# Gate computation placed between the projections, and the head norm of the mLSTM tiles split in two halves

## The chip, the cores and the metric

One Trainium2 chip, all 8 cores, each working on one sequence of the batch with no exchange between them. The metric is the device time in microseconds of the slowest core. The engines of a core are called PE (TensorE), DVE (VectorE), ACT (ScalarE), POOL (GpSimd) and SP (SyncE).

## The reference

One decoder layer, batch 8, 4096 tokens, width 1024. A normalised input is projected to 8192 columns; one branch is a dilated window attention, the other an mLSTM. The part that the change touches is the mLSTM branch:

```python
xc = jax.nn.silu(_causal_conv(x_m, conv_w, conv_b))
qm = xc @ w_qm;  km = xc @ w_km * (M_HEAD_DIM ** -0.5);  vm = x_m @ w_vm      # per head, 256 x 256
gates = concat(qm, km, vm) @ w_if + b_if
log_i = gates[..., :M_HEADS]
log_f = jax.nn.log_sigmoid(gates[..., M_HEADS:])
hm = _mlstm_chunkwise(qm, km, vm, log_i, log_f)        # chunks of 128 tokens, state carried along
hm = jax.nn.sigmoid(o_m) * hm
hm = _layer_norm(hm) * mh_norm_w                       # over the 256 columns of each head
hm = hm + skip_m * xc
y_m = (hm * jax.nn.silu(z_m)) @ w_pm
```

## The kernel before

Each core works through 8 blocks of 512 tokens. A block is a fixed sequence of phases with a barrier of all engines between them: rotary q/k and v projections and attention (phase ABC), the mLSTM branch (phase DE, lines 787 to 1004), and the gates of the merge, the output projections and the final norm (phase FG). All instructions are written out by a Python program; `Sched` keeps for each named buffer its last writer and its readers and adds the semaphore waits. Every engine executes its own list in the order in which the program emits it, so the order of the source is the order of each queue.

Weights are streamed: 21 chunks of 1 MB a block go through the two slots of `wst`, and the next-but-one chunk is asked for when a chunk is done (`w_done`). Projections take the next of six PSUM banks, PB0 to PB5, from `rot()` (line 499); 116 banks are taken in a block. A projection of 512 columns is 8 matmuls of 128 x 512 (a chunk of work below).

Phase DE in the order of the source:

- XM (lines 818 to 834): eight projections of x_m, j = 0 to 7. For each, ACT copies PSUM to `xmT` (line 825), DVE makes four passes of the convolution into `cacc`, ACT takes the Silu into `xcT` (line 833).
- ZM (835 to 843): eight projections of z_m; ACT takes the Silu of each into `zmT`.
- OM (844 to 852): eight projections of o_m; ACT takes the Sigmoid into `om`.
- q/k (855 to 865): sixteen projections of xcT with the resident weights `wq_b` and `wk_b`, two matmuls each; ACT evicts them to `qmT` and `kmT`.
- The gates (871 to 903). PE multiplies xcT and xmT by `AB` (the product of the head weights and w_if) for all four tiles of 128 tokens, 64 matmuls with 8 columns, into PB3. DVE adds the bias (`gsb4`), ACT takes Exp and Ln (`ge4`, `gn4`), PE forms cumulative and total sums in fp32 from `gn4`, DVE makes `gv4`, PE transposes it, DVE takes the maximum, PE spreads it (`mx16`), DVE runs a short chain over four tiles (`gp4`, `gM4`, `mp4`, `gx4`), and ACT takes one Exp of `gx4`. All of it uses bank PB3.
- Four tiles t (995 to 1001), with the three functions `e_pre` (907), `e_state` (939) and `e_h2` (967). `e_pre(t)` makes v and k (matmuls with `wv_b`, `wk_b` into PB4 and PB5; ACT evicts to `vt`, which needs gx4, and `kt`) and the masked product `smT`. `e_state(t)` scales the state (`Cb`, ACT), updates it (`Cst`, DVE) and makes the output `hg` (PE, then five small DVE steps for each head). `e_h2(t)` is the head norm: DVE statistics of hg, ACT Sqrt, DVE reciprocal and `nmr`, ACT `hn`, PE transposes hn eight times into `ptA`, and for each j ACT makes `e1` (skip times xcT) and DVE makes `e2` and `yminT`. The order is e_pre(0), e_state(0), and then for each t: e_pre(t+1), e_state(t+1), e_h2(t).

In the profile both e1 and e2 are called `e`, numbered buffers lose their number, and PB0 to PB2 are `ps_s`, PB3 to PB5 `pb`. The order that matters around the change:

```python
for t in range(4):
    if t < 3:
        e_pre(t + 1)
        e_state(t + 1)
    e_h2(t)
```

Of the kernel before, what the change touches and what calls it, by code (L numbers as in the profile page):

```python
# [20 lines left out]
P = 128  # L21
# [204 lines left out]
def build_nc(S_LEN=4096, dbg=False):  # L226
# [45 lines left out]
    with ExitStack() as st:  # L272
# [272 lines left out]
        for a in range(NBLK):  # L545
# [261 lines left out]
            hn = A.alloc("hn", [P, D], BF16)  # L807
# [5 lines left out]
            e1 = [A.alloc("e1_0", [P, 128], F32), A.alloc("e1_1", [P, 128], F32)]  # L813
            e2 = [A.alloc("e2_0", [P, 128], F32), A.alloc("e2_1", [P, 128], F32)]
            if a == 0:
                print('phase DE end', A.off)
            cp("pool", xmT[:, :, 0:3], halo[:, :, 0:3], ["halo"], ["xm_halo"])
            for c in range(2):
                w, wn = w_cur(a, CK_XM0 + c)
                for jj in range(4):  # L820
                    j = c * 4 + jj
                    bi = jj % 2
                    ps, psn = rot()
                    proj_feat(ps, psn, w, wn, jj * 128)
# [9 lines left out]
                w_done()
            for c in range(2):
                w, wn = w_cur(a, CK_ZM0 + c)
                for jj in range(4):
# [4 lines left out]
                    act(zmT[:, j, :], ps, AF.Silu, [psn], [("zmT", j)])
                w_done()
            for c in range(2):
# [6 lines left out]
                w_done()  # L851
            xc_all = [("xcT", j) for j in range(8)]
# [17 lines left out]

            ptBf = ptB[:].bitcast(F32)
            for c in range(4):
                tokc = slice(c * P, (c + 1) * P)
                tokxc = slice(3 + c * P, 3 + (c + 1) * P)
                for j in range(8):
                    mm(PB[3][:, c * 8:(c + 1) * 8], xcT[:, j, tokc], AB[:, j, :], j == 0, False, [("xcT", j), "AB"], ["PB3"], inc=False)
                for j in range(8):
                    mm(PB[3][:, c * 8:(c + 1) * 8], xmT[:, j, tokxc], AB[:, 8 + j, :], False, j == 7, [("xmT", j), "AB"], ["PB3"], inc=(j == 7))
            g4 = gsb4[:].rearrange("p (c g) -> p c g", g=8)
            tt("dve", g4, PB[3][:, 0:32].rearrange("p (c g) -> p c g", g=8), bif_bc[:].unsqueeze(1).to_broadcast([P, 4, 8]),  # L880
               ALU.add, ["PB3", "bif_bc"], ["gsb4"])
            act(ge4[:].rearrange("p (c h) -> p c h", h=4), g4[:, :, 4:8], AF.Exp, ["gsb4"], ["ge4"], scale=-1.0)
            act(gn4[:], ge4[:], AF.Ln, ["ge4", "cols"], ["gn4"], bias=one_col)
            for c in range(4):
                mm(PB[3][:, 32 + c * 4:36 + c * 4], tri_f, gn4[:, c * 4:(c + 1) * 4], True, True, ["cmat", "gn4"], ["PB3"])
                mm(PB[3][:, 48 + c * 4:52 + c * 4], ones_f, gn4[:, c * 4:(c + 1) * 4], True, True, ["cmat", "gn4"], ["PB3"])
            tt("dve", gv4[:].rearrange("p (c h) -> p c h", h=4), g4[:, :, 0:4], PB[3][:, 32:48].rearrange("p (c h) -> p c h", h=4),
               ALU.add, ["gsb4", "PB3"], ["gv4"])
            tr(PB[3][0:16, 128:256], gv4[:], ident_f, ["gv4", "cmat"], ["PB3"])
            S.op("dve", lambda e, o=mx16[0:16, 0:1], i=PB[3][0:16, 128:256]: e.reduce_max(o, i, axis=AX.X), reads=["PB3"], writes=["mx16"])  # L890
            ts("dve", mx16[0:16, 16:32], ident_f[0:16, 0:16], mx16[0:16, 0:1], None, ALU.mult, None, ["mx16", "cmat"], ["mxd16"])
            mm(PB[3][:, 64:80], ones_f[0:16, :], mx16[0:16, 16:32], True, True, ["cmat", "mxd16"], ["PB3"])
            cp("dve", gp4[:], PB[3][:, 32:80], ["PB3"], ["gp4"])
            if a > 0:
                cp("dve", mp4[:, 0:4], mp4[:, 16:20], ["mp4"], ["mp4"])
            for c in range(4):
                tt("dve", gM4[:, c * 4:(c + 1) * 4], mp4[:, c * 4:(c + 1) * 4], gp4[:, 32 + c * 4:36 + c * 4], ALU.max, ["mp4", "gp4"], ["gM4"])
                tt("dve", mp4[:, (c + 1) * 4:(c + 2) * 4], gM4[:, c * 4:(c + 1) * 4], gp4[:, 16 + c * 4:20 + c * 4], ALU.subtract,
                   ["gM4", "gp4", "mp4"], ["mp4"])
            tt("dve", gx4[:, 0:16], mp4[:, 0:16], gM4[:], ALU.subtract, ["mp4", "gM4"], ["gx4a"])  # L900
            tt("dve", gx4[:, 16:32], gv4[:], gM4[:], ALU.subtract, ["gv4", "gM4"], ["gx4b"])
            tt("dve", gx4[:, 32:48], gp4[:, 0:16], gM4[:], ALU.subtract, ["gp4", "gM4"], ["gx4c"])
            act(gx4[:], gx4[:], AF.Exp, ["gx4a", "gx4b", "gx4c"], ["gx4"])
            if a == 0:
                dump("gx4", gx4[:], ["gx4"], [P, 48])
# [61 lines left out]
            def e_h2(t):  # L967
# [29 lines left out]
            for t in range(4):  # L997
# [3 lines left out]
                e_h2(t)  # L1001
# [180 lines left out]
```

How the kernel before makes its waits and increments, by code:

```python
            def run(eng, e):  # L153
                for fn, waits, inc in self.ops[e]:
                    emb = None
                    if EMBED and fn is not None and waits and e == "pe":
                        emb = waits[-1]
                        waits = waits[:-1]
                    for k, v in waits:
                        eng.wait_ge(sems[k], v)
                    if fn is None:
                        continue
                    ins = fn(eng)
                    if emb is not None:
                        ins._wait_ge(sems[emb[0]], emb[1])
                    if inc is not None:
                        ins.then_inc(sems[inc], 16 if isinstance(inc, tuple) else 1)
```

## Time and profile before

| | us |
|---|---|
| median of 2 runs | 3983.71 (3980.53 to 3986.88) |
| the profiled execution, its time | 3974.6 |
| its span on the slowest core | 3973.0 (cores: 3932.8 to 3973.0) |
| PE busy | 2394.4 (60%) |
| DVE busy | 1845.6 (46%) |
| ACT busy | 1433.2 (36%) |

The profile is that of one execution, on the slowest core. Its times are microseconds from the first instruction of the core. The eight blocks begin their phase DE every 441 to 468 us. Matmul ends are modelled.

### The profile page before, as it was taken

To read this page: it belongs to the slowest core of one execution; us is meant where nothing else is said; L and a number is where in the kernel's file an instruction comes from. 1 tells how busy PE (TensorE), PEld (TensorE's weight loads), DVE (VectorE), ACT (ScalarE), POOL (GpSimd) and SP (SyncE) were. 2 spreads that over 40 slices of the span, in tenths; PEclk is the share of its full clock that TensorE was granted. 3 is DMA by queue.
4 is the path that set the end of the run, shared out by engine and by line. 5 is a ranking of instruction groups with operands and counts; after the bars stand their busy time and mean duration, and the time that the engine had idled before them with its cause. 6 is when DMAs were issued, how large, how long until landed. Compare 5 with 4: busy or idle time off the path is not lost.

```text
span 3973.0 us, 44660 instructions; the slowest of 8 cores (3932.8 to 3973.0 us)
## 1 busy us (share of the span) xinstructions
PE 2394.4 (60%) x13392; PEld 1347.1 (34%) x13528; DVE 1845.6 (46%) x4314; ACT 1433.2 (36%) x2443; POOL 53.5 (1%) x132
## 2 busy tenths in 40 slices
PE   3304674577566674576556674776656774666746
PEld 3203432243323532244323532344322542235322
DVE  0001635564446634565445625365335735356354
ACT  0002443334423544344433543334433443235341
POOL 1000000000000000000000000000000000000000
PEclk9856685887578776887678785887767885776757
DMA  9992110311032011311022010320122110320102
GB/s 171 127 111 70 54 64 32 127 64 51 14 117 94 14 64 43 117 64 39 26 106 96 22 64 3 136 85 22 43 85 85 54 64 1 117 89 17 64 22 96
DMA packets 77307, 271.62 MB, mean 68 GB/s; under 512 B 9232, under 2 KB 35984, under 8 KB 55568
## 3 DMA queue, kind: packets, MB, share of 16 engines
q1 hardware_dynamic: 52336, 244.27, 17.5%
q0 software_dynamic: 24736, 24.48, 5.8%
q8 instruction: 115, 1.88, 0.2%
q14 instruction: 120, 0.98, 0.1%
HBM read 276.43 MB, written 38.80 MB: 79 GB/s over the span
## 4 chain that ended last, share of the span: by engine, by line
PE 40%; DVE 22%; ACT 14%; issue 14%; DMA 7%; another core or an unknown queue 1%; DVEq 1%; ACTq 0%; SPq 0%; POOL 0%; POOLq 0%
PE pb L331 20%; PE ps_s L331 16%; DVE cacc L362 3%; DMA stg<-w_ada 3%; PE ptA L335 3%; ACT hT L343 3%; ACT PT L348 3%; DVE e L362 2%; DVE stat L712 2%; ACT hn L343 1%; DVE sm L353 1%; DVE t L362 1%; DVE Cst L362 1%; DMA xtn<-x 1%
## 5 line engine op out<-in xcount | busy, mean ns | idle before, releaser
L331 PE MATMUL ps_s<-hT,wst 128*128 128x512 bf16 x999 | 266.4, 422 | 95.1 <-ACT xmT L348 40.1
L331 PE MATMUL ps_s<-wst,hT 128*128 128x512 bf16 x1108 | 280.0, 401 | 64.0 <-ACT rs L343 49.4
L331 PE MATMUL pb<-wst,hT 128*128 128x512 bf16 x1140 | 279.6, 395 | 38.1 <-ACT rs L343 37.1
L353 DVE TENSOR_TENSOR sm<-ps_s,mg 128x640 f32<-128x640 f32 (+4 forms) x384 | 215.8, 618 | 173.6 <-PE ps_s L331 165.4
L331 PE MATMUL pb<-hT,wst 128*128 128x512 bf16 x1001 | 255.1, 411 | 63.7 <-ACT xmT L348 33.6
L331 PE MATMUL pb<-V,PT 128*128 128x128 bf16 x1344 | 144.3, 282 | 237.9 <-ACT PT L348 237.2
L343 ACT ACTIVATE Pb<-sm,stat 128x1536 bf16<-128x1536 f32 (+4 forms) x128 | 181.3, 1416 | 223.8 <-DVE stat L357 223.6
L343 ACT ACT_TABLE_LOAD x66 | 84.7, 1283 | 452.1 <-DVE mv_n L521 96.4
L331 PEld LDWEIGHTS pb<-V,PT 128*128 128x128 bf16 x1344 | 117.4, 128 | 266.4 <-issue 266.2
L712 DVE TENSOR_REDUCE stat<-sm 128x1 f32<-128x1536 f32 (+4 forms) x128 | 198.8, 1553 | 13.5 <-DVE sm L353 0.5
L335 PE MATMUL ptA<-ident_b,hn 128*128 128x128 bf16 x256 | 47.6, 288 | 248.8 <-ACT hn L343 238.2
L331 PEld LDWEIGHTS ps_s<-hT,wst 128*128 128x128 bf16 x1032 | 106.5, 105 | 244.1 <-issue 154.1
L331 PEld LDWEIGHTS ps_s<-wst,hT 128*128 128x128 bf16 x1144 | 117.2, 105 | 190.9 <-issue 89.5
L331 PEld LDWEIGHTS pb<-hT,wst 128*128 128x128 bf16 x1016 | 103.9, 104 | 210.6 <-issue 119.7
L331 PEld LDWEIGHTS pb<-wst,hT 128*128 128x128 bf16 x1160 | 118.3, 105 | 166.4 <-issue 62.6
L331 PE MATMUL ps_s<-KT,QT 128*128 128x128 bf16 x1344 | 162.4, 285 | 11.5 <-DVE sm L353 9.6
L519 DVE BATCH_NORM_STATS2 bn_n<-xtn 128x6 f32<-128x512 f32 x56 | 38.3, 684 | 266.5 <-DMA xtn<-x 263.2
L362 DVE SCALAR_TENSOR_TENSOR cacc<-xmT,convw,cacc 128x512 f32<-128x512 bf16 x192 | 144.3, 752 | 20.4 <-DVE cacc L357 0.5
L348 ACT COPY PT<-ptA 128x1024 bf16<-128x1024 bf16 (+1 forms) x128 | 127.1, 993 | 38.8 <-PE ptA L335 31.1
L331 PEld LDWEIGHTS ps_s<-KT,QT 128*128 128x128 bf16 x1344 | 134.2, 129 | 17.7 <-issue 15.2
L335 PE MATMUL ptA<-ident_b,Pb 128*128 128x128 bf16 x992 | 115.5, 285 | 31.8 <-ACT Pb L343 31.8
L362 DVE SCALAR_TENSOR_TENSOR e<-ptA,mhw,e 128x128 f32<-128x128 bf16 x256 | 88.7, 347 | 93.1 <-ACT e L989 93.1
(203 smaller groups left out, 4166.2 us busy)
## 6 DMA issues: line engine op xcount, KB each, us to landing
wst<-wbf SPq DMA_DIRECT2D x168, 1024.0 KB, 4.8
wbf<-w_in POOLq DMA_DIRECT2D x16, 1024.0 KB, 86.4
xr<-x SPq DMA_DIRECT2D x32, 512.0 KB, 5.3
y<-xr SPq DMA_DIRECT2D x32, 512.0 KB, 2.6
xtn<-x SPq DMA_DIRECT2D x28, 512.0 KB, 7.6
stg<-w_ada SPq DMA_DIRECT2D x6, 2048.0 KB, 39.8
wbf<-w_pm POOLq DMA_DIRECT2D x2, 1024.0 KB, 65.8
wbf<-w_out POOLq DMA_DIRECT2D x2, 1024.0 KB, 49.8
```

Of the source, the lines that this page charges most:

```text
L331: S.op("pe", lambda e: e.matmul(out, lhsT, rhs, start=start, stop=stop), reads=reads, writes=writes, inc=inc)
L335: S.op("pe", lambda e: e.transpose(out, in_, ident), reads=reads, writes=writes, inc=inc)
L343: S.op("act", lambda e: e.activation(out, in_, func, scale=scale, **kw), reads=reads, writes=writes)
L348: S.op("act", lambda e: e.copy(out, in_), reads=reads, writes=writes)
L353: S.op(eng, lambda e: e.tensor_tensor(out, a, b, op), reads=reads, writes=writes)
L362: S.op("dve", lambda e: e.scalar_tensor_tensor(out, a, s, b, op0, op1), reads=reads, writes=writes)
L519: S.op("dve", lambda e, o=bn[:, t, hf, :], i=xs[:, hf * 512:(hf + 1) * 512]: e.bn_stats(o, i), reads=[xn], writes=[("bn", t)])
L712: S.op("dve", lambda e, o=stat[:, 16 + ub:17 + ub], i=sm[ub][:, 0:ncol]: e.reduce_max(o, i, axis=AX.X), reads=smr, writes=[("stat0", ub)])
```

## The change

Two edits in phase DE. No arithmetic is changed.

First, the gate computation is cut into four functions that are called between the projections: `g_stage1` (the 64 matmuls, the bias, Exp, Ln) after XM, `g_stage2` (the sums from gn4, gv4, a first part of gp4) after ZM, `g_stage3` (transpose and maximum) after the first half of OM, `g_stage4` (the spread maximum, the rest of gp4, the chain over the tiles and the Exp of gx4) after OM and ahead of q/k. Second, `e_h2` is split into `e_h2a` (statistics to hn) and `e_h2b` (transposes, e1, e2, yminT), and e_h2b runs one tile later; hn gets two buffers for this, and e1 and e2 use the storage of the convolution buffers `cacc`.

```diff
-            hn = A.alloc("hn", [P, D], BF16)
+            hn = [A.alloc("hn0", [P, D], BF16), A.alloc("hn1", [P, D], BF16)]
-            e1 = [A.alloc("e1_0", [P, 128], F32), A.alloc("e1_1", [P, 128], F32)]
-            e2 = [A.alloc("e2_0", [P, 128], F32), A.alloc("e2_1", [P, 128], F32)]
+            e1 = [cacc[0][:, 0:128], cacc[0][:, 128:256]]
+            e2 = [cacc[1][:, 0:128], cacc[1][:, 128:256]]
+            def g_stage1():
+                for c in range(4):
+                    for j in range(8):
+                        mm(PB[3][:, c * 8:(c + 1) * 8], xcT[:, j, tokc], AB[:, j, :], ...)
+                    for j in range(8):
+                        mm(PB[3][:, c * 8:(c + 1) * 8], xmT[:, j, tokxc], AB[:, 8 + j, :], ...)
+                tt("dve", g4, ...); act(ge4, ..., AF.Exp); act(gn4[:], ge4[:], AF.Ln, ...)
+            def g_stage2():
+                for c in range(4):
+                    mm(PB[3][:, 32 + c * 4:36 + c * 4], tri_f, gn4[:, c * 4:(c + 1) * 4], ...)
+                    mm(PB[3][:, 48 + c * 4:52 + c * 4], ones_f, gn4[:, c * 4:(c + 1) * 4], ...)
+                tt("dve", gv4, ...)
+                cp("dve", gp4[:, 0:32], PB[3][:, 32:64], ["PB3"], ["gp4"])
+            def g_stage3():
+                tr(PB[3][0:16, 128:256], gv4[:], ident_f, ["gv4", "cmat"], ["PB3"])
+                (reduce_max and the diagonal, on DVE)
+            def g_stage4():
+                mm(PB[3][:, 64:80], ones_f[0:16, :], mx16[0:16, 16:32], True, True, ["cmat", "mxd16"], ["PB3"])
+                cp("dve", gp4[:, 32:48], PB[3][:, 64:80], ["PB3", "gp4"], ["gp4"])
+                (the chain gM4, mp4 over four tiles and gx4, on DVE)
+                act(gx4[:], gx4[:], AF.Exp, ["gx4a", "gx4b", "gx4c"], ["gx4"])
             for c in range(2):
                 w, wn = w_cur(a, CK_XM0 + c)
...
+            g_stage1()
             for c in range(2):
                 w, wn = w_cur(a, CK_ZM0 + c)
...
+            g_stage2()
             for c in range(2):
                 w, wn = w_cur(a, CK_OM0 + c)
...
                 w_done()
+                if c == 0:
+                    g_stage3()
+            g_stage4()
             (q/k projections; the old gate block behind them is removed)
...
             e_pre(0)
             e_state(0)
             for t in range(4):
                 if t < 3:
                     e_pre(t + 1)
                     e_state(t + 1)
-                e_h2(t)
+                e_h2a(t)
+                if t > 0:
+                    e_h2b(t - 1)
+            e_h2b(3)
```

## Rows read from the trace of the kernel before

**Rows 1.** The page, busy us, share of the span and instructions of each engine.

```profile
PE 2394.4 (60%) x13392; PEld 1347.1 (34%) x13528; DVE 1845.6 (46%) x4314; ACT 1433.2 (36%) x2443; POOL 53.5 (1%) x132
```

**Rows 2.** Windows of the fifth block: stretch, its length, busy us, PEclk, DMA, GB/s.

```profile
2296.00:2338.00 42.00, 29.31 (x109) 11.52 (x112) 21.92 (x32) 11.99 (x20) 3.55 (x9) 0.85 0.21 75
...
2377.00:2481.00 104.00, 42.54 (x200) 21.89 (x200) 61.72 (x223) 43.17 (x93) 0.00 (x0) 0.55 0.00 1
```

**Rows 3.** Waits of the whole execution: who for whom, us, times, longest.

```profile
PE ptA L335 <- ACT hn L343: 238.2, 32, 10.2
...
ACT gx L343 <- DVE gx L353: 70.8, 8, 9.1
```

**Rows 4.** Timeline, XM and ZM, fifth block: start, us, engine, operation [idle before].

```profile
2311.43 3.62 PE L331 MATMUL pb<-hT,wst 128*128 128x512 bf16 x16
2315.83 1.89 PE L331 MATMUL pb<-hT,wst 128*128 128x512 bf16 x8 [0.79 <-ACT xmT L348]
...
2336.74 0.72 ACT L343 ACTIVATE xcT<-cacc,convb 128x512 bf16<-128x512 f32 x1 [3.25 <-DVE cacc L362]
...
2338.09 3.61 PE L331 MATMUL pb<-hT,wst 128*128 128x512 bf16 x16 [2.57 <-ACT zmT L343]
```

**Rows 5.** Timeline of the same block, q/k projections, gates and the first tile.

```profile
2355.36 0.59 PE L331 MATMUL ps_s<-xcT,wq_b 128*128 128x512 bf16 x2
...
2356.11 0.58 ACT L348 CAST qmT<-ps_s 128x512 bf16<-128x512 f32 x1
...
2363.21 0.34 PE L331 MATMUL pb<-AB,xcT 128*128 128x8 bf16 x8 [0.79 <-ACT kmT L865]
2363.26 0.79 ACT L865 ACTIVATE kmT<-pb 128x512 bf16<-128x512 f32 x1
...
2364.62 0.34 PE L331 MATMUL pb<-AB,xmT 128*128 128x8 bf16 x8
...
2365.34 1.28 ACT L343 ACT_TABLE_LOAD   x1 [1.29 <-DVE gsb L353]
...
2367.50 3.55 PE L331 MATMUL pb<-gn,cmat 128*128 128x4 f32 x16 [2.54 <-ACT gn L343]
...
2372.70 0.57 PE L331 MATMUL pb<-mx,cmat 16*128 16x16 f32 x2 [0.86 <-DVE mx L357]
...
2376.34 0.24 ACT L343 ACTIVATE gx<-gx 128x48 f32<-128x48 f32 x1 [9.10 <-DVE gx L353]
2376.68 1.57 ACT L922 ACTIVATE vt<-pb,gx 128x256 bf16<-128x256 f32 x4
...
2377.67 1.87 PE L331 MATMUL pb<-wk_b,xcT 128*128 128x256 bf16 x8 [2.57 <-ACT vt L922]
```

**Rows 6.** Timeline of PE at the start of phase FG, same block.

```profile
2481.52 7.52 PE L331 MATMUL ps_s<-hT,wst 128*128 128x512 bf16 x23 [6.16 <-DVE yminT L353]
2488.88 5.34 PE L331 MATMUL pb<-hT,wst 128*128 128x512 bf16 x24
2494.06 5.34 PE L331 MATMUL ps_s<-hT,wst 128*128 128x512 bf16 x23
```

**Rows 7.** Timeline of PE, the gn matmuls of the sixth block.

```profile
2826.44 2.41 PE L331 MATMUL pb<-gn,cmat 128*128 128x4 f32 x16 [2.54 <-ACT gn L343]
```

**Rows 8.** Timeline of the fifth block, head norm of tile 0 and tile 2.

```profile
2411.33 1.84 PE L335 MATMUL ptA<-ident_b,hn 128*128 128x128 bf16 x8 [7.78 <-ACT hn L343]
...
2412.57 0.68 ACT L989 ACTIVATE e<-xcT,skipc 128x128 f32<-128x128 bf16 x2
...
2412.97 1.91 PE L331 MATMUL pb<-wv_b,xmT 128*128 128x256 bf16 x8
2413.35 0.35 DVE L362 SCALAR_TENSOR_TENSOR e<-ptA,mhw,e 128x128 f32<-128x128 bf16 x1 [2.86 <-ACT e L989]
...
2417.40 1.55 ACT L922 ACTIVATE vt<-pb,gx 128x256 bf16<-128x256 f32 x4
...
2431.70 0.48 DVE L362 SCALAR_TENSOR_TENSOR hg<-ps_s,dcol,om 128x256 f32<-128x256 f32 x1
```

More of the change, by code:

```diff
@@ new lines, in g_stage1 @@
+            def g_stage1():
+                for c in range(4):
+                    tokc = slice(c * P, (c + 1) * P)
+                    tokxc = slice(3 + c * P, 3 + (c + 1) * P)
+                    for j in range(8):
+                        mm(PB[3][:, c * 8:(c + 1) * 8], xcT[:, j, tokc], AB[:, j, :], j == 0, False, [("xcT", j), "AB"], ["PB3"], inc=False)
+                    for j in range(8):
+                        mm(PB[3][:, c * 8:(c + 1) * 8], xmT[:, j, tokxc], AB[:, 8 + j, :], False, j == 7, [("xmT", j), "AB"], ["PB3"], inc=(j == 7))
+                tt("dve", g4, PB[3][:, 0:32].rearrange("p (c g) -> p c g", g=8), bif_bc[:].unsqueeze(1).to_broadcast([P, 4, 8]),
+                   ALU.add, ["PB3", "bif_bc"], ["gsb4"])
+                act(ge4[:].rearrange("p (c h) -> p c h", h=4), g4[:, :, 4:8], AF.Exp, ["gsb4"], ["ge4"], scale=-1.0)
+                act(gn4[:], ge4[:], AF.Ln, ["ge4", "cols"], ["gn4"], bias=one_col)
@@ new lines, in g_stage3 @@
+            def g_stage3():
+                tr(PB[3][0:16, 128:256], gv4[:], ident_f, ["gv4", "cmat"], ["PB3"])
+                S.op("dve", lambda e, o=mx16[0:16, 0:1], i=PB[3][0:16, 128:256]: e.reduce_max(o, i, axis=AX.X), reads=["PB3"], writes=["mx16"])
+                ts("dve", mx16[0:16, 16:32], ident_f[0:16, 0:16], mx16[0:16, 0:1], None, ALU.mult, None, ["mx16", "cmat"], ["mxd16"])
+            def g_stage4():
+                mm(PB[3][:, 64:80], ones_f[0:16, :], mx16[0:16, 16:32], True, True, ["cmat", "mxd16"], ["PB3"])
+                cp("dve", gp4[:, 32:48], PB[3][:, 64:80], ["PB3", "gp4"], ["gp4"])
+                if a > 0:
+                    cp("dve", mp4[:, 0:4], mp4[:, 16:20], ["mp4"], ["mp4"])
+                for c in range(4):
+                    tt("dve", gM4[:, c * 4:(c + 1) * 4], mp4[:, c * 4:(c + 1) * 4], gp4[:, 32 + c * 4:36 + c * 4], ALU.max, ["mp4", "gp4"], ["gM4"])
+                    tt("dve", mp4[:, (c + 1) * 4:(c + 2) * 4], gM4[:, c * 4:(c + 1) * 4], gp4[:, 16 + c * 4:20 + c * 4], ALU.subtract,
+                       ["gM4", "gp4", "mp4"], ["mp4"])
+                tt("dve", gx4[:, 0:16], mp4[:, 0:16], gM4[:], ALU.subtract, ["mp4", "gM4"], ["gx4a"])
+                tt("dve", gx4[:, 16:32], gv4[:], gM4[:], ALU.subtract, ["gv4", "gM4"], ["gx4b"])
+                tt("dve", gx4[:, 32:48], gp4[:, 0:16], gM4[:], ALU.subtract, ["gp4", "gM4"], ["gx4c"])
+                act(gx4[:], gx4[:], AF.Exp, ["gx4a", "gx4b", "gx4c"], ["gx4"])
+                if a == 0:
+                    dump("gx4", gx4[:], ["gx4"], [P, 48])
@@ L869, in build_nc @@
                 dump("kmT", kmT[:], [("kmT", j) for j in range(8)], [P, 8, BLK], BF16)
[L871 to L905, printed above, removed]
             def e_pre(t):
@@ L966, in e_state, with e_h2a @@
                         ALU.mult, ALU.mult, [psn, ("dcolD", h), ("om", t, h // 2)], [("hg", tb, h)])
-            def e_h2(t):
+            def e_h2a(t):
                 tb = t % 2
@@ L988, in e_h2 @@
                     bi = j % 2
-                    S.op("act", lambda e, o=e1[bi][:], i=xcT[:, j, tok], sc=skipc[:, j:j + 1]: e.activation(o, i, AF.Identity, scale=sc),
+                    S.op("act", lambda e, o=e1[bi], i=xcT[:, j, tok], sc=skipc[:, j:j + 1]: e.activation(o, i, AF.Identity, scale=sc),
                          reads=[("xcT", j), "skipc"], writes=[("e1", bi)])
-                    stt(e2[bi][:], ptA[:, j * 128:(j + 1) * 128], mhw[:, j:j + 1], e1[bi][:], ALU.mult, ALU.add,
+                    stt(e2[bi], ptA[:, j * 128:(j + 1) * 128], mhw[:, j:j + 1], e1[bi], ALU.mult, ALU.add,
                         ["ptA", "mhw", ("e1", bi)], [("e2", bi)])
-                    tt("dve", yminT[:, j, tok], e2[bi][:], zmT[:, j, tok], ALU.mult, [("e2", bi), ("zmT", j)], [("yminT", j)])
+                    tt("dve", yminT[:, j, tok], e2[bi], zmT[:, j, tok], ALU.mult, [("e2", bi), ("zmT", j)], [("yminT", j)])
             e_pre(0)
```

15 lines of the change are left out of this document (12 added, 3 removed).

## The prediction

> **What bounds the kernel now.** I read the page first. No engine is full: PE is busy for 60% of the span, DVE 46%, ACT 36% [rows 1]. So the kernel is a string of stages, each held by its own waits, and the busy shares say little. Next I took the stretches of one block, the fifth (its first xmT copy is at 2300.4 us). The windows give PE 29 of 42 us in the convolution stretch and 42.5 of 104 us in the mLSTM tiles, where the granted clock is 0.55 and DVE (61.7 us) and ACT (43.2 us) work in turns [rows 2]. The timeline then says what each stretch waits for. The eight blocks are alike: the exposed wait of the gate Exp is 8.9 us on average over the eight (70.8 us) against 9.1 in this one, and PE's wait for hn is 7.4 us on average of 32 tiles (238.2 us) [rows 3]. I therefore cost one block and take it eight times.
>
> In the convolution stretch ACT is in order: copy xmT(j), wait for the four DVE passes of the convolution (3.25 us), Silu, then copy xmT(j+1). The period is some 4.5 us, of which 3.25 are the wait for DVE [rows 4]. PE needs far less, so it runs ahead until all six PSUM banks are full. XM7, the last x_m projection, is issued at 2311.43 together with ZM0; ZM1 to ZM5 follow one at a time, each released by a bank that ACT frees; only ZM6 and ZM7 are left when the last Silu ends at 2337.46 [rows 4]. Dense projections run at 5.18 us for 24 matmuls, from 2488.88 to 2494.06, or 0.216 us each [rows 6]; so do the o_m projections, and the first q/k projection starts at 2355.36, 17.9 us after that Silu [rows 4, 5].
>
> Behind the q/k projections lies the gate chain. The last kmT copy ends at 2364.05 and the first vt starts at 2376.68: 12.6 us in which PE does only small things [rows 5].
>
> **Change, part 1: the gates move into the projections.** What it removes is that 12.6 us. What it adds, in the order of PE's queue, from the Silu end X = 2337.46:
>
> - Stage 1 needs xcT(7) and stands ahead of ZM0 in PE's queue. ZM0 to ZM5, six chunks that were done by X, now come behind it. All eight are then on the path: 64 x 0.216 = 13.8 us, where two were before. XM7 would end near 2313.2, so PE idles for 24 us.
> - The 64 xcT and xmT gate matmuls take 1.75 us in all [rows 5]. After an idle stretch PE works at the 1.2 GHz level at first: behind the 6.2 us wait at the end of the tiles, three chunks need 7.36 us where the next three need 5.18, a loss of 2.2 us [rows 6]. I charge it once. Bounds: zero if the clock rises at once, and 2.2 + 1.75 if the gate matmuls themselves run at half speed and the dense work still starts low.
> - Stage 2, after ZM: 16 fp32 records on gn take 3.55 us at the low level and 2.41 in a block where the clock was up [rows 5, 7]. Behind dense work I take 2.4.
> - The gates always use bank PB3. By the rotation (6 banks, 116 chunks a block), in every block exactly one of stages 2, 3 and 4 finds PB3 just written by the chunk ahead of it and waits for one eviction, some 0.7 us (0.58, as the qmT copy, and the hand-over) [rows 5]. Bounds 0 and 0.7.
> - o_m: 64 x 0.216 = 13.8 us. Stage 3's transpose in the middle: no row of mine has it alone; 0.4, a little under the 0.57 of the mx matmuls [rows 5]. Its DVE pieces lie beside o_m.
>
> The sum to the end of o_m is 0.1 + 1.75 + 2.2 + 13.8 + 0.7 + 2.4 + 13.8 + 0.4 = 35.2 us after X, or 2372.6, against 17.9.
>
> - Stage 4 is not hidden. ACT's queue holds the gate Exp in front of the sixteen q/k evictions. The Exp waits for the mx matmul (0.57), the DVE chain (from 2373.27 to 2376.34, 3.07) and, new, a table load, since the table of the sigmoids is in (1.28 and its issue, 1.29); 0.34 more to the next ACT instruction [rows 5]. PE fills six banks meanwhile and stops. Then come the q/k evictions, from 2356.11 to 2364.05, 7.94 us, paced by ACT in both kernels [rows 5].
> - So the first vt starts at 2372.6 + 0.57 + 3.07 + 1.29 + 0.34 + 7.94 = 2385.8. Before it is 2376.7. **Plus 9.1 us a block.** The gate chain is gone from its old place, and 17.2 us of projection time plus 4.6 us of a late ACT have come for it.
> - The other new table load (back to Silu for zmT) and the load for the first Exp delay zmT's evictions by about 4 us after stage 1; the six banks give PE 10 us of cover, so zero. Without that cover it would be 1.3 us for each.
>
> Credit: before, the first tile's wk matmuls run at the low level after the gate pauses, 8 of 256 columns in 1.87 us [rows 5]; 512 columns in 0.216 make 0.9 of it. Now they follow the q/k projections directly, which brings the first smT and Cst forward by 1.0 us, and by a little more for the matmuls on kmT and qmT behind them. Bounds 0 and 1.5. I take 1.1: **8.0 us a block.**
>
> The Trainium skill (ScalarE: Activation LUTs, sections What ACT_TABLE_LOAD costs and Rules for kernel authors) speaks against this change: it puts a switch of table set at 1283 ns plus about 1380 ns of drain and asks for grouping by set, which two extra switches a block undo. The rows show the first part and no drain: the load at 2365.34 is followed by its Exp 1.29 us later [rows 5]. By the page's 2.66 us the one exposed switch would cost 1.4 us more a block, 11 us in all. I go by the row.
>
> **Part 2: the head norm in two halves.** Before, a tile is state, bn, Sqrt, hn, eight transposes, eight e/yminT pairs. PE waits 7.8 us for hn, which is what the eye catches. But who waits for PE? ACT starts vt(2) at 2417.40, right after the last e1, though its wv matmuls ended at 2414.88; and smT, Cst and hg follow (the last hg ends 14.8 us after vt) [rows 8]. The path is ACT and DVE, in order, and the change keeps all their work. Step by step:
>
> - h2a(0) stays, h2b(0) leaves the place between hn(0) and vt(2): vt(2) starts at 2412.57 instead of 2417.40, **-4.8**.
> - In h2b(0), (1), (2) ACT's queue still has hn(t) ahead of e1(t-1), so DVE waits for hn as before. Only the last transposes drop out: PE ends them at 2413.17 and DVE's first e is at 2413.35, while ACT began its first two e1 at 2412.57 (0.68 for both), so that the first was there some 0.3 us sooner [rows 8]: 3 x -0.3 = **-0.9**. In this stage the pipelining buys nothing else.
> - At the end stands one h2b more, h2b(3). Its eight pairs take 8 x 0.66 = 5.3 us (ACT issues the last six e1, in step with DVE, between 2413.35 and 2417.40 [rows 8]). Its transposes write ptA, which h2b(2) reads to its last e; so PE starts only then: 0.1 + about 1.1 + 0.2, a hole of 1.1 us on DVE. The 1.1 is an estimate from the 1.84 us of the eight transposes [rows 8], in which PE still waits three times for a piece of hn. **+6.4.** Bounds +6.0 (fast transposes) and +7.1 (the full 1.84 us).
>
> Net **+0.65** a block, bounds 0.2 and 1.4. The renamed e1/e2 storage moves nothing: cacc is idle then. hn twice is only space. No DMA is added; the weights for OM0 are requested after ZM0 and have 7 us of ZM1 and stage 2 to land.
>
> **Sum:** (8.0 + 0.65) x 8 = 69 us. On the profiled execution that is 3973.0 to about 4042 of span (its own time was 3974.6). The median of the runs shown is 9 us higher, 3983.7, and gives **4053 us**, 1.7% slower. What a measurement of this kernel can tell from no change is about 2%, 80 us, so the likeliest case lies just inside.
>
> **Rivals.**
>
> 1. *The clock is kinder.* No loss after the idle, no PB3 wait: 8.65 - 2.2 - 0.7 = 5.75 a block, 4030 us. For it: in the convolution stretch PE waits in each period and the mean granted clock is still 0.85 [rows 2]. Against: the 24 us of idling are new. 0.14.
> 2. *The clock is harsher.* Gate matmuls low and dense work low still (+1.75), stage 2 at 3.55 (+1.15), no credit in the first tile (+1.1), long transposes (+0.75): 13.4 a block, 107 us, 4091 us. For it: in this block gn ran at the low level after only 2.5 us of waiting, and in the next at the high one [rows 5, 7]. Against: there it followed small matmuls, here it follows 14 us of dense ones. 0.28.
> 3. *PE is the bound of the tile stage, and its wait for hn vanishes.* 7.4 us for three tiles in four, 24 tiles: -179 us; with +64 from part 1, 3869 us, faster. It decides where vt(t+2) starts when its wv matmuls end, not when ACT has issued the last e1. Against: the 2.5 us between 2414.88 and 2417.40. 0.06.
> 4. *The run-ahead is not lost*, because xcT(7) comes before the banks are full. The six chunks (10.4 us) and the restart (2.2 us) fall out: 8.65 - 10.4 - 2.2 = -3.95 a block, 3952 us. Against: PE takes its queue in order, and ZM1 waits for a bank at 2315 already, 22 us before xcT(7) [rows 4]. 0.04.
>
> **Chances.** Forecast 0.48 (its own range 4038 to 4068), rival 1 0.14, rival 2 0.28, rival 3 0.06, rival 4 0.04. The range for 8 in 10 reaches from a little below rival 1 to rival 2: 4022 to 4092. Slower by over 2% (above 4063): rival 2 and a sliver of the forecast, 0.31. Faster: rival 3, 0.06. Within 2%: 0.63.
>
> **What would show it.** Right: one idle stretch of PE of about 24 us before the gate matmuls; ZM dense behind them; gate Exp with a table load of its own and an ACT wait of about 3 us before it; first vt about 85 us after the first xmT copy (before 76); tile stage from first vt to last yminT at 103 to 105 us (before 104); 16 table loads more. Wrong: a vt(2) or vt(3) that starts right at its wv matmuls' end, or ZM chunks ahead of the gates.

## The result and the profile after

The changed kernel takes 4022.97 us, the median of 11 runs (4009.19 to 4178.51). The kernel before, run beside it on the same chips, takes 3967.48, the median of 10 runs (3954.74 to 4088.25). In 5 of the 11 runs and in 2 of the 10 the cores of a die were held at a lower clock, and the ratio is taken over the others, whose medians are 4017 us (4009 to 4023) and 3961 us (3955 to 3987). It is **1.0126 (95%: 1.0097 to 1.0155)**, 50 us or 1.3% slower. That is inside the 2% of "no change", and the interval excludes a gain. The prediction said 4053 us, with a range of 4022 to 4092, and a loss of 69.

The profiled execution has a span of 4010.7 us:

```profile
span 4010.7 us, 44607 instructions; the slowest of 8 cores (3990.5 to 4010.7 us)
...
PE 2318.0 (58%) x13384; PEld 1328.8 (33%) x13528; DVE 1845.8 (46%) x4322; ACT 1460.3 (36%) x2459; POOL 53.7 (1%) x132
...
L343 ACT ACT_TABLE_LOAD x82 | 105.2, 1283 | 496.3 <-DVE mv_n L521 92.2
```

Beside [rows 1], PE is busy for 76 us less and ACT for 27 more, and the kernel is slower. ACT's share is 16 more table loads of 1.283 us (20.5 us) and small pieces. Of PE's 76 us, 27 lie between the first xmT copy and the first vt (11 of them are the gn matmuls, 3.55 in [rows 5], 1.84 below), 24 in the tiles (42.54 in [rows 2], 39.48 below, at a granted clock of 0.55 and 0.58) and 26 between and behind the phases DE. PE has the same work in both kernels, so less busy time of it says nothing here about the time of the kernel.

Where the time went, with one row for each stretch (in the first two rows means over the 8 cores and 8 blocks, in the others over the cores, us):

| | before | after | difference |
|---|---|---|---|
| first xmT copy to first vt | 77.07 | 84.24 | +7.17 |
| first vt to last yminT (the tiles) | 103.60 | 103.88 | +0.28 |
| the two, times 8 | 1445.4 | 1505.0 | +59.6 |
| seven stretches between phases DE | 1916.8 | 1909.1 | -7.7 |
| last yminT of the kernel, from the start | 3854.4 | 3907.8 | +53.4 |
| last yminT to the end | 99.0 | 96.0 | -3.0 |

The phase itself lost 7.45 us a block, nearly all of it ahead of the first vt. The fifth block again (its first xmT copy is now at 2330.7, its last Silu ends at X = 2367.78); windows with stretch, length, busy us of PE, PEld, DVE, ACT and POOL, PEclk, DMA, GB/s:

```profile
2327.00:2368.00 41.00, 16.51 (x72) 7.20 (x75) 21.93 (x32) 10.96 (x17) 3.54 (x9) 0.67 0.14 51
2368.00:2403.00 35.00, 33.81 (x204) 16.76 (x209) 1.41 (x9) 13.93 (x21) 0.00 (x0) 0.93 0.27 92
...
2415.00:2519.00 104.00, 39.48 (x204) 22.34 (x201) 61.68 (x223) 43.70 (x93) 0.00 (x0) 0.58 0.00 1
```

In the convolution stretch PE is busy for 16.5 us, where [rows 2] show 29.3; behind X it is busy for 33.8 of 35 us. The work has moved from where it was free to where it is not. The tile stretch is as in [rows 2]. PE's timeline (start, us, engine, operation, idle before) shows how:

```profile
2341.70 1.89 PE L331 MATMUL pb<-hT,wst 128*128 128x512 bf16 x8
2363.95 0.33 PE L331 MATMUL pb<-AB,xcT 128*128 128x8 bf16 x7 [20.36 <-ACT xmT L348]
2367.93 0.17 PE L331 MATMUL pb<-AB,xcT 128*128 128x8 bf16 x1 [3.65 <-ACT xcT L343]
...
2369.83 5.09 PE L331 MATMUL pb<-hT,wst 128*128 128x512 bf16 x15 [0.24 <-issue]
...
2385.12 1.84 PE L331 MATMUL pb<-gn,cmat 128*128 128x4 f32 x16
2386.82 5.34 PE L331 MATMUL ps_s<-wst,hT 128*128 128x512 bf16 x23
...
2394.73 0.27 PE L335 MATMUL pb<-cmat,gv 128*16 128x128 f32 x1 [0.84 <-ACT om L343]
...
2401.85 0.39 PE L331 MATMUL pb<-mx,cmat 16*128 16x16 f32 x2
2402.17 0.60 PE L331 MATMUL ps_s<-xcT,wq_b 128*128 128x512 bf16 x2
...
2407.41 1.01 PE L331 MATMUL ps_s<-xcT,wq_b 128*128 128x512 bf16 x2 [2.43 <-ACT qmT L348]
```

Behind the last x_m projection PE stands for 20.36 us, does the first seven gate matmuls, and stands again for the last Silu. Only then comes ZM0, which in [rows 4] was issued right behind XM7. The q/k projections begin at 2402.17, X + 34.4, where [rows 4, 5] have X + 17.9. They stop after six banks, because ACT, in order, has the Exp in front of their evictions:

```profile
2369.97 1.28 ACT L343 ACT_TABLE_LOAD   x1 [2.18 <-DVE gsb L353]
2371.26 0.22 ACT L343 ACTIVATE ge<-gsb 128x16 f32<-128x16 f32 x1
...
2405.26 1.28 ACT L343 ACT_TABLE_LOAD   x1 [2.64 <-DVE gx L353]
2406.55 0.24 ACT L343 ACTIVATE gx<-gx 128x48 f32<-128x48 f32 x1
2406.70 0.57 ACT L348 CAST qmT<-ps_s 128x512 bf16<-128x512 f32 x1
...
2413.92 0.70 ACT L915 ACTIVATE kmT<-pb 128x512 bf16<-128x512 f32 x1
2415.01 1.57 ACT L936 ACTIVATE vt<-pb,gx 128x256 bf16<-128x256 f32 x4 [0.39 <-PE pb L331]
```

Of the tiles, the head norm of tile 0 and the second part of the last tile:

```profile
2468.34 2.07 ACT L343 ACTIVATE hn<-hg,nmr,rs 128x256 bf16<-128x256 f32 x4 [0.65 <-DVE nmr L362]
...
2474.85 1.55 ACT L936 ACTIVATE vt<-pb,gx 128x256 bf16<-128x256 f32 x4
...
2511.83 0.35 DVE L362 SCALAR_TENSOR_TENSOR cacc<-ptA,mhw,cacc 128x128 f32<-128x128 bf16 x1
2512.32 1.01 PE L335 MATMUL ptA<-ident_b,hn 128*128 128x128 bf16 x8 [10.66 <-DVE cacc L362]
2513.51 0.35 DVE L362 SCALAR_TENSOR_TENSOR cacc<-ptA,mhw,cacc 128x128 f32<-128x128 bf16 x1 [0.94 <-PE ptA L335]
```

vt(2) now comes 34.9 us after the first vt and not 40.0 (means of the blocks), as h2b(0) has left its place. At the end the eight pairs of h2b(3) stand alone, behind a hole in which the transposes wait for the last reader of ptA (e is called `cacc` here, after its new storage).

### The profile page after: what moved, and what is told of

Read it like the earlier page. It is cut to its first block, busy times and chain, and to the rows that moved or that the text cites. A ratio compares the mean times of both kernels' runs of the same rounds, so it can differ in the third digit from the quotient of the medians.

```text
span 4010.7 us, 44607 instructions; the slowest of 8 cores (3990.5 to 4010.7 us)
## 1 busy us (share of the span) xinstructions
PE 2318.0 (58%) x13384; PEld 1328.8 (33%) x13528; DVE 1845.8 (46%) x4322; ACT 1460.3 (36%) x2459; POOL 53.7 (1%) x132
## 4 chain that ended last, share of the span: by engine, by line
PE 39%; DVE 23%; ACT 14%; issue 14%; DMA 7%; another core or an unknown queue 1%; DVEq 1%; ACTq 0%; SPq 0%; POOL 0%; POOLq 0%
PE pb L331 19%; PE ps_s L331 16%; DVE cacc L362 6%; PE ptA L335 3%; ACT hT L343 3%; ACT PT L348 2%; DMA stg<-w_ada 2%; DVE t L362 2%; DVE stat L712 2%; ACT hn L343 1%; DVE sm L353 1%; DVE Cst L362 1%; DMA xtn<-x 1%; DVE xr L353 1%
## 5 line engine op out<-in xcount | busy, mean ns | idle before, releaser
L343 ACT ACT_TABLE_LOAD x82 | 105.2, 1283 | 496.3 <-DVE mv_n L521 92.2
L331 PE MATMUL ps_s<-hT,wst 128*128 128x512 bf16 x995 | 255.1, 413 | 45.2 <-DVE yminT L353 30.8
L331 PE MATMUL pb<-hT,wst 128*128 128x512 bf16 x997 | 244.2, 401 | 24.2 <-DVE yminT L353 18.8
L331 PEld LDWEIGHTS pb<-hT,wst 128*128 128x128 bf16 x1016 | 104.2, 103 | 157.9 <-issue 53.4
L331 PE MATMUL pb<-wk_b,xcT 128*128 128x256 bf16 x256 | 53.2, 370 | 158.2 <-ACT vt L936 157.1
L335 PE MATMUL ptA<-ident_b,hn 128*128 128x128 bf16 x256 | 33.2, 310 | 180.9 <-DVE cacc L362 180.9
```

Of the source, the lines that this page charges most:

```text
L331: S.op("pe", lambda e: e.matmul(out, lhsT, rhs, start=start, stop=stop), reads=reads, writes=writes, inc=inc)
L335: S.op("pe", lambda e: e.transpose(out, in_, ident), reads=reads, writes=writes, inc=inc)
L343: S.op("act", lambda e: e.activation(out, in_, func, scale=scale, **kw), reads=reads, writes=writes)
```

## Experiments

All ratios are to the kernel before, measured beside the kernel in question, with 95% intervals. X is the end of the last Silu. The time to the first vt (counted from the first xmT copy) and the tile stage (first vt to last yminT) are means over the blocks and all 8 cores of the profiled execution; figures "after X", and others where it is not said, are block means of its slowest core.

**Which half of the change costs the time?** `gates_only` has the four gate functions between the projections, and e_h2, hn and e1/e2 as before. `norm_only` is the other half.

```diff
 gates_only:
-                e_h2a(t)
-                if t > 0:
-                    e_h2b(t - 1)
-            e_h2b(3)
+                e_h2(t)
 norm_only:
-            g_stage1()   (and stages 2 to 4)
+            (the gate block behind the q/k projections, as before)
```

> Only part 1 of the change (the gates between the projections), head norm as before. Theory A (the gate placement costs all of it, by the lost run-ahead of PE): first vt 84 us after the first xmT copy instead of 77, tile stage at 103.6 us as before, time 1.012 to 1.016 of before (about +55 us). Rival B (the head norm in two halves makes the loss, the gate placement is neutral): first vt may move, but the ratio is 0.998 to 1.002.

> Only part 2 (the head norm in two halves, gates as before). Theory A (ACT and DVE in turns set the tile stage, PE's wait for hn lies off the path): PE's wait for hn falls from 238 us to under 60 us, the tile stage stays at 103.6 us within 0.7 us, ratio 0.999 to 1.002. Rival C (PE's wait was on the path): tile stage near 81 us, ratio 0.955. Rival B: ratio 1.010 to 1.014.

Measured: gates_only 1.0136 (1.0116 to 1.0156); first vt at 84.40, tiles 103.37. The whole loss is in the gates. norm_only has no ratio with an interval: it rests on two runs, 3958.57 and 3966.18, where the kernel before took 3954.89 to 3968.79 in eleven. Its profile has the first vt at 77.24 and tiles of 104.20, 0.6 us longer than before (0.65 on the slowest core). Its list of waits (who for whom, us, times, longest):

```profile
PE ptA L335 <- DVE cacc L362: 180.5, 16, 12.5
```

PE's 238 us of waiting for hn [rows 3] are gone from the list and 180.5 us of waiting for the readers of ptA stand in it, while the tiles take the same time. So neither wait lay on the path; this is what decides against rival 3.

**Is the loss of the run-ahead what stage 1 costs?** `gates_behind_zm` keeps everything and calls each stage one place later.

```diff
-            g_stage1()
             (ZM)
-            g_stage2()
+            g_stage1()
             (OM, first half)
-                    g_stage3()
+                    g_stage2()
             (OM, second half)
+            g_stage3()
             g_stage4()
```

> The changed kernel with stage 1 moved behind the z_m projections, stage 2 behind the first half of o_m, stages 3 and 4 behind all of o_m; the same work, the same table loads, the late Exp still in front of the q/k evictions. Theory A (the six chunks that PE ran ahead, 10.4 us, and the restart are the cost of stage 1): first vt 10 to 12 us earlier than in the changed kernel, at 72 to 74 us, ratio to before 0.988 to 0.993. Rival D (the loss comes from the late Exp and the table loads, run-ahead is worth nothing): first vt within 2 us of 84, ratio 1.009 to 1.015.

Measured: 0.9949 (0.9933 to 0.9964), faster than before. PE's timeline of its fifth block (its last Silu ends at 2326.3):

```profile
2326.88 3.61 PE L331 MATMUL pb<-hT,wst 128*128 128x512 bf16 x16 [1.05 <-ACT zmT L343]
2330.33 0.34 PE L331 MATMUL pb<-AB,xcT 128*128 128x8 bf16 x8
2331.94 5.34 PE L331 MATMUL ps_s<-wst,hT 128*128 128x512 bf16 x24
...
2339.85 1.92 PE L331 MATMUL pb<-gn,cmat 128*128 128x4 f32 x16 [0.84 <-ACT om L343]
```

Two z_m chunks are left behind the Silu, as in [rows 4]. The first vt comes at 74.6, 9.6 us before that of the changed kernel and 2.5 before the original. Both expectations, 72 to 74 us and 0.988 to 0.993, were missed by a little: stage 3 now has no work beside it (its short chain is exposed), and the q/k projections begin at X + 25.1. Calling the stages one place later is worth 1.8% of the kernel.

**What does the restart behind the idle stretch cost?** `pe_filled` and `pe_filled_more` put extra matmuls into ptB, whose results nobody reads, ahead of stage 1, so that PE does not stand still: 96 and 110 a block.

```diff
+            for i in range(FILL):
+                mm(ptBf[:, 0:512], hT[:, i % 8, 0:128], hT[:, (i + 3) % 8, :], True, True, hT_all, ["ptB"], inc=(i == FILL - 1))
             g_stage1()
```

> The changed kernel with 96 matmuls of 512 columns more in each block, written to a free PSUM bank that nobody reads, between the last x_m projection and stage 1, so that PE does not idle there (96 x 0.216 = 20.7 us in a hole of 24). Theory E (the restart after the hole costs 1.5 us of z_m time a block): z_m at full rate from its first chunk, first vt at 82.5 to 83 us instead of 84.2, ratio to before 1.008 to 1.011. Rival F (the clock at the restart costs nothing on the path): first vt at 84.2, ratio 1.0126. If the extra matmuls run past the last Silu the time is longer than that of the changed kernel.

> As pe_filled, with 110 instead of 96 extra matmuls a block into the unread bank: in pe_filled a hole of 3 to 5 us was left ahead of stage 1, and z_m still began at the low level, so that run did not tell. Here the hole is under 1.5 us. Theory E (the restart costs 1.5 to 2 us a block): z_m from the end of the gate matmuls to gn 13.9 to 14.4 us instead of 15.6; first vt at 82.3 to 83 us, ratio 1.008 to 1.011, unless the extra matmuls run past the last Silu, by at most 1 us. Rival F: z_m still 15.6 us, ratio 1.0126 or more.

Measured with 96: 1.0135 (1.012 to 1.015), gn at X + 17.9 and no gain. The run did not test what it was for. In its fifth block (here on core 4, which is not the slowest) the extra work ends 4 us before the last Silu, and the z_m chunks begin at the low level all the same, as they do in all 64 blocks of the 8 cores (timeline, then the window of the same stretch):

```profile
2346.96 0.32 PE L334 MATMUL pb<-AB,xcT 128*128 128x8 bf16 x7 [0.51 <-ACT xmT L351]
2350.93 0.17 PE L334 MATMUL pb<-AB,xcT 128*128 128x8 bf16 x1 [3.65 <-ACT xcT L346]
...
2352.45 6.10 PE L334 MATMUL pb<-hT,wst 128*128 128x512 bf16 x16
```

```profile
2353.00:2357.00 4.00, 4.00 (x11) 1.36 (x9) 0.00 (x0) 2.67 (x4) 0.00 (x0) 0.50 0.00 0
```

With 110 the granted clock stays up through stage 1 of the fifth block (windows of stage 1 and of the start of ZM; then the timeline):

```profile
2364.00:2366.00 2.00, 1.85 (x59) 1.72 (x61) 0.19 (x1) 0.00 (x0) 0.00 (x0) 1.00 0.00 0
2366.00:2370.00 4.00, 4.00 (x20) 1.80 (x19) 0.00 (x0) 3.85 (x6) 0.00 (x0) 1.00 0.02 4
```

```profile
2339.59 23.91 PE L334 MATMUL ptB<-hT 128*128 128x512 bf16 x108
...
2365.72 3.40 PE L334 MATMUL pb<-hT,wst 128*128 128x512 bf16 x15
```

15 matmuls take 3.40 us where the changed kernel needs 5.09. But the level did not stay up everywhere. On this core, the slowest, z_m begins low in the third and the eighth block (window of the latter, at the start of ZM):

```profile
3759.00:3762.00 3.00, 2.97 (x7) 1.06 (x7) 0.09 (x1) 1.81 (x3) 0.00 (x0) 0.50 0.02 5
```

So its mean, gn at X + 16.17 instead of 17.67 or 1.5 us, is too small a price. Over the 8 cores the level stayed up in 55 of 64 blocks. In these gn starts at X + 15.8, which is 2.1 us earlier than in the same blocks of the changed kernel; in the other nine the gain is 0.4. **The restart costs 2.1 us a block**, about what was predicted (2.2). Over all 64 blocks gn is 1.8 us earlier and the first vt 1.7 us, at 82.6, where 82.3 to 83 was expected. The ratio is 1.0111 (1.0091 to 1.0131), too near to that of the changed kernel for the time to show it. The first vt is still 5.5 us later than in the kernel before, so most of the loss is the order and not the clock.

**What does sharing bank PB3 cost?** `gates_in_ptB` gives the gate matmuls a bank of their own, ptB, idle at that time.

```diff
-                        mm(PB[3][:, c * 8:(c + 1) * 8], xcT[:, j, tokc], AB[:, j, :], ..., ["PB3"], ...)
+                        mm(ptBf[:, c * 8:(c + 1) * 8], xcT[:, j, tokc], AB[:, j, :], ..., ["ptB"], ...)
     (and all other uses of PB[3] in the four functions)
```

> The changed kernel with all gate matmuls in bank ptB, which the projections do not use, instead of PB3. It prices the PB3 waits of stages 2 to 4, predicted at 0.7 us a block. Theory J: from the last Silu to the mx matmul 33.4 us instead of 34.0, first vt 0.5 to 0.7 us earlier, ratio to before 1.011 to 1.012, hardly to be told from the 1.0126 of the changed kernel but plain in the trace. Rival: the waits are covered elsewhere, and the interval stays at 34.0.

Measured: 1.0124 (1.0093 to 1.0154). The mx matmul comes at X + 33.25 instead of 34.03, and the first vt 0.8 us earlier: the price of the wait is 0.8 where the prediction put 0.7, and too small for the ratio to show.

**What does the late Exp cost?** `exp_behind_qk` issues the Exp of gx4 behind the q/k evictions.

```diff
             def g_stage4():
-                act(gx4[:], gx4[:], AF.Exp, ["gx4a", "gx4b", "gx4c"], ["gx4"])
             (q/k projections)
+            act(gx4[:], gx4[:], AF.Exp, ["gx4a", "gx4b", "gx4c"], ["gx4"])
```

> The changed kernel, but the Exp of gx4 stands behind the sixteen q/k evictions in ACT's queue instead of in front of them; the short DVE chain stays where it is. Theory G (ACT's wait in front of the q/k evictions is on the path): first eviction 0.75 us after the first q/k matmul instead of 4.6, the table load then comes behind the last one; first vt 2.3 us earlier, at 81.9 after the first xmT copy, ratio to before 1.007 to 1.010. Rival H (PE sets the end of the q/k stage, ACT's wait is covered): first vt at 84, ratio 1.0126.

Measured: 1.0116 (1.0099 to 1.0134). ACT's timeline:

```profile
2399.87 0.58 ACT L348 CAST qmT<-ps_s 128x512 bf16<-128x512 f32 x1 [0.26 <-PE ps_s L331]
...
2407.04 0.78 ACT L912 ACTIVATE kmT<-pb 128x512 bf16<-128x512 f32 x1
2407.84 1.28 ACT L343 ACT_TABLE_LOAD   x1
2409.13 0.24 ACT L343 ACTIVATE gx<-gx 128x48 f32<-128x48 f32 x1
2409.46 1.57 ACT L934 ACTIVATE vt<-pb,gx 128x256 bf16<-128x256 f32 x4
```

The first eviction comes 0.7 us after its matmul (in the changed kernel 4.6), the sixteen take 7.94 us as ever, and load and Exp stand openly behind them. The first vt is 1.7 us earlier, at 82.6 (expected 2.3, at 81.9). The tiles are 0.3 us longer, since the first smT is then 3.54 us behind vt and not 2.93. What is left, 1.4 us a block, is 11 us, which the ratio can't tell from the changed kernel's. In the profile the mechanism is plain; in the time it is not shown.

**Can the gates be hidden at all?** `gates_inside_qk` puts stage 1 behind the first half of OM, ge4 and gn4 behind OM, and stages 2 to 4 between the groups of q/k projections, with the Exp behind them.

```diff
+                if c == 0:
+                    g_stage1()          (OM)
+            g_act()                     (Exp and Ln, behind OM)
             for h in range(4):
                 (four q/k projections)
+                if h < 3:
+                    (g_stage2, g_stage3, g_stage4)[h]()
+            act(gx4[:], gx4[:], AF.Exp, ...)
```

> The gates placed so that no step waits: stage 1 behind the first half of o_m, its Exp and Ln behind the last Sigmoid, stages 2, 3 and 4 each behind four of the q/k projections, the Exp of gx4 behind the last q/k eviction; no table load more than before. Head norm in two halves as in the changed kernel. Theory A (run-ahead kept and chain hidden): first vt at 68.5 to 70 us after the first xmT copy, against 77.1 before and 84.2 changed; ratio to before 0.980 to 0.986. Rival I (PE or PB3 waits inside q/k give it back): first vt at 73 or later, ratio 0.990 or more.

Measured: 0.9936 (0.9917 to 0.9956), first vt at 74.3 where 68.5 to 70 was expected. PE's timeline says what was overlooked:

```profile
2341.34 0.59 PE L331 MATMUL pb<-xcT,wk_b 128*128 128x512 bf16 x2
2343.94 2.08 PE L331 MATMUL pb<-gn,cmat 128*128 128x4 f32 x16 [2.01 <-ACT kmT L912]
2345.88 1.01 PE L331 MATMUL ps_s<-xcT,wq_b 128*128 128x512 bf16 x2
...
2350.11 0.27 PE L335 MATMUL pb<-cmat,gv 128*16 128x128 f32 x1 [0.84 <-ACT kmT L912]
```

A q/k projection writes PB3 just ahead of a gate stage, which waits for its eviction. The q/k stage takes 16.0 us from its first matmul to its last eviction, against 8.7 before.

**Which work order would shorten the tiles?** `tiles_reordered` is gates_inside_qk with the tile stage in another order, so that vt and Cb of tile t+2 stand ahead of the hn and e1 of tile t in ACT's queue.

```diff
-            e_pre(0)
-            e_state(0)
+            e_pre(0); e_cb(0); e_state(0); e_pre(1); e_cb(1)
             for t in range(4):
-                if t < 3: e_pre(t + 1); e_state(t + 1)
-                e_h2a(t)
-                if t > 0: e_h2b(t - 1)
-            e_h2b(3)
+                if t < 3: e_state(t + 1)        (Cb taken out, smT at its start)
+                if t > 0: e_tr(t - 1); e_h2b(t - 1)
+                if t < 2: e_pre(t + 2)
+                e_h2a(t)                        (without hn)
+                if t < 2: e_cb(t + 2)
+                e_hn(t)
+            e_tr(3); e_h2b(3)
```

> gates_inside_qk, and the tiles in another order: v and k of tile t+2 and its scaled state are asked of ACT ahead of the head norm's hn, and e1, e2, yminT of tile t-1 ahead of the statistics of tile t, so that DVE does not wait for hn. No work is added or left out. Theory A' (the tile stage is set by ACT and DVE waiting for one another in order, DVE's own work being 62 us of it): tile stage 84 to 92 us instead of 104, ratio to before 0.945 to 0.960. Rival C' (the order on ACT and DVE does not matter, PE's matmuls at the low clock level set the tiles): tile stage over 100 us, ratio within 0.005 of gates_inside_qk.

Measured: 0.9759 (0.9717 to 0.98). The tiles take 92.8 us (expected 84 to 92), 11 less, with the same work (window of the tile stretch):

```profile
2354.00:2447.00 93.00, 38.23 (x206) 20.80 (x205) 61.39 (x224) 43.69 (x94) 0.00 (x0) 0.65 0.00 1
```

DVE's 61.4 and ACT's 43.7 us are those of [rows 2]; only the turns in which they wait for each other have become fewer. hg of tiles 2 and 3 follow that of the tile before by 16.1 and 20.2 us, where it was 21.7 and 25.0 in gates_inside_qk and 26.4 and 25.3 in the kernel before. The ratio missed its expectation (0.945 to 0.960), as it counted on the gates being hidden, which they were not. Against gates_inside_qk the tiles save 87 us, the time only some 70: the profiled execution took 3877 us where the two others counted took 3855, and in it the stretches between phases DE sum to 1933 to 1943 us on cores 0 to 3, whose granted clock was 0.757, and to 1913 to 1920 on the others, at 0.773.

**Both repairs together.** `best` is tiles_reordered with the gates in ptB.

> tiles_reordered with its gate matmuls in bank ptB. In gates_inside_qk the q/k stage took 16.0 us from its first matmul to the last kmT eviction, before it was 8.7; 2.6 of the difference are the Exp and Ln ahead of the evictions, 2.3 the gate matmuls. Theory K (the rest, some 2.5 us, are waits on PB3, which the evictions and the gates share): 12 to 14 us, first vt 2 to 4 us earlier than in tiles_reordered, ratio 0.968 to 0.972. Rival L (the stages wait for their own chain on ACT and DVE): still 16 us, ratio 0.976.

Measured: **0.9667 (0.9639 to 0.9695)**, from two runs of 3827 and 3828 us, a little better than expected. PE's timeline of the same place:

```profile
2298.66 0.59 PE L331 MATMUL pb<-xcT,wk_b 128*128 128x512 bf16 x2
2300.41 1.92 PE L331 MATMUL ptB<-gn,cmat 128*128 128x4 f32 x16 [1.15 <-ACT gn L343]
2302.18 0.59 PE L331 MATMUL ps_s<-xcT,wq_b 128*128 128x512 bf16 x2
...
2303.91 0.27 PE L335 MATMUL ptB<-cmat,gv 128*16 128x128 f32 x1
2304.02 0.59 PE L331 MATMUL pb<-xcT,wq_b 128*128 128x512 bf16 x2
```

The waits for PB3 are gone. Over all cores the q/k stage takes 12.6 us where tiles_reordered, which differs in the bank alone, takes 15.6, and the first vt comes at 70.5 instead of 74.5. With stages 2 to 4 inside the q/k stage, where ACT frees a bank every half microsecond, sharing the bank costs 4.0 us a block (3.0 in this stage, 1.0 ahead of it, where stage 1 uses the bank); in the changed kernel it was 0.8.

## Why the prediction was right or wrong

The direction, the forecast of less than 2% and the mechanism were right. Two sizes failed: the base of the sum, and the term "Plus 9.1 us a block" for the path to the first vt, which is 7.04. The time of the runs in the ratio, 4017 us, lies 5 us below the range (4022 to 4092); that the median of all eleven runs, 4023, falls just inside it is no merit of the forecast.

**The base.** The forecast added its 69 us to 3983.7, a median of two runs; the eight runs in the ratio average 3966.7, 17 us less. Of the 36 us between 4053 and 4017 this is 17, and the remaining 19 are the 69 that should have been 50. The profiled execution, 3974.6, would have been the better base, and was at hand. Around either of these a range of the same width would have held the measured time.

**The steps up to the first vt.** On the slowest core, in us after X, block means:

| | forecast | measured |
|---|---|---|
| gate matmuls of stage 1 | 1.75 | 1.5 |
| gn starts | 17.85 | 17.67 |
| gn up to the next projection | 2.4 | 1.7 |
| mx starts (end of o_m) | 35.2 | 34.03 |
| mx to the start of the Exp | 4.93 | 4.73 |
| Exp to the first q/k eviction | 0.34 | 0.15 |
| sixteen evictions | 7.94 | 7.92 |
| first vt | 48.4 | 46.83 |
| first vt, before | 39.22 (fifth block) | 39.79 |

- *All eight z_m chunks behind the Silu*: right, and it is the loss. One call place later, it is a gain.
- *The restart*: right, 2.1 for 2.2, by the blocks of pe_filled_more in which the level stayed up.
- *gn*: mis-sized, by 0.7. 2.41 [rows 7] was the fastest seen before, but not the price at the high level throughout: that is 1.7. Where "the clock was up" stood in the text, it was up only in part: the window 2826 to 2829 of the kernel before has a granted clock of 0.78.
- *PB3's wait*: right, 0.8 for 0.7.
- *The small rests*: from gn's end to mx, from mx to the Exp and from the Exp to the first eviction 0.3, 0.2 and 0.2 us less than put, 0.7 together.
- *The late Exp*: right, with its own table load in front and ACT's wait of 2.64 us before that. No drain is seen: the load at 2405.26 is followed by its Exp 1.29 us later, and in exp_behind_qk the load starts 0.02 us behind the kmT eviction. The Trainium skill (ScalarE: Activation LUTs, What ACT_TABLE_LOAD costs) adds about 1380 ns of drain to the load; all 82 loads together take 105.2 us, and the row decides.
- *One block for eight*: the fifth block has its first vt at 39.22 before, the mean is 39.79. Choosing it added 0.6 us a block to the difference. The waits of [rows 3] that were to show that blocks are alike cover the Exp and hn, and not the way to the first vt: over the eight blocks of this core it is 74.5 to 79.4 us from the first xmT copy.

Together the path to the first vt is 7.04 us longer (slowest core) and not 9.1. Of the 2.1 between them 0.7 is gn, 0.7 the small rests, 0.6 the one block for eight and the rest the start of gn.

**The credit of the first tile** was put at 1.1 us and is about 0.3. This error runs the other way and hides 0.8 us a block of the one above. The first smT does come 0.9 us earlier, and hg of tile 0 by 0.56. But hg of tile 1 is ahead by only 0.29, and in gates_only the end of the tiles by 0.1 (0.2 over all cores). The step that failed is to count the lead of the first smT and Cst in full as a lead of the end: in the turns of ACT and DVE most of a lead at the start is given back. Which turn takes it was not followed up.

**The head norm** was right in the steps that were followed: vt(2) 4.8 earlier forecast, 40.0 to 35.3 in norm_only; a hole of 1.1 on DVE forecast, 0.94 measured; the net 0.65 forecast, 0.65 measured in norm_only. In the full change 0.3 to 0.4 remains, with the credit above in it.

**The sum.** 9.1 - 1.1 + 0.65 = 8.65 a block was forecast; 7.04 - 0.3 + 0.65 = 7.4 comes of the measured terms (7.45 is measured over all cores), 59 us over eight blocks. That is 10 us of the 19. The other 9 lie outside phase DE, where the change touches nothing: the stretches between the phases are 7.7 us shorter together, the start is 1.4 us longer and the end 3.0 us shorter, which makes 50 us in the profiled executions, as the ratio has it. The forecast put this at nothing. In the eight kernels with the gates moved and the tiles in their old order these stretches sum to 1909 to 1914 us, in the two with the gates in their old place to 1915 and 1917, but in `best`, whose gates are moved too, to 1916, and the cores of one execution differ by up to 17 us. So it is not shown that the change shortens them, and why they differ **stays open**.

**The rivals.** 3 fell by norm_only and by the place of vt. 4 fell by the timeline: PE waited 20 us in front of stage 1. Rival 2 fell: of its list only the credit was lost, and not all of it; the gate matmuls run nearly as fast at the low level, and gn ran at the high one. Rival 1 was the nearest of the rivals in number, 5.75 a block, and its 4030 us are nearer to 4017 than the forecast is, but that is luck: its mechanism was absent, for the restart was there at 2.1 us and so was the PB3 wait at 0.8.

## What to carry to other kernels

An engine that takes its queue in order may be well ahead of the others, and that lead is invisible in busy shares; before placing an operation, ask what its operand waits for and how many instructions behind it would already have run. Here the four gate stages cost 1.3% with the first in front of the z_m projections, and gain 0.5% when each is called one place later. Before removing a long wait, ask who waits for the waiter: PE's 238 us were worth nothing, while another order of ACT's and DVE's queues was worth 87 us in the same stage. And before taking a mean over blocks as the price of something, look at whether it was there in each: the mean of eight blocks gave the restart 1.5 us, the blocks in which it was really gone 2.1.

## What the hardware showed

- The gates' bf16 matmuls hardly feel the clock. The window 2368 to 2370 of the changed kernel, in stage 1, has a granted clock of 0.50, that is the 1.2 GHz level:

```profile
2368.00:2370.00 2.00, 1.76 (x58) 1.71 (x60) 0.19 (x1) 0.03 (x1) 0.00 (x0) 0.50 0.04 8
```

  Eight matmuls with 8 columns follow the eight before by 0.213 us; in pe_filled_more at 1.00 (2.4 GHz) by 0.20. The sixteen fp32 matmuls on gn do feel it: 3.55 us at the low level [rows 5], 1.84 at the high one.
- In the fifth block of pe_filled_more the clock stayed up behind 23.9 us of dense work, seven small matmuls, a pause of 0.42 us and the other small ones. In the fifth block of pe_filled (core 4), after dense work, a pause of 0.51 us, seven small matmuls, a pause of 3.65 us and the other small ones, ZM began at 0.50. The length of the pause alone does not sort the blocks: on the slowest core of pe_filled_more it was 0.67 us in the eighth block, where ZM began at 0.50, and 1.59 in the second, where the clock stayed up.
